# First chunk of w_in for q ahead of the context: three groups of q before the context's keys

## The diff under test

The transfer of `win` chunk 0 is issued ahead of the second half of the rope tables and of the context. The groups of q for tiles 0, 1 and 2 run ahead of the context's keys; the first scores stand between the context's two value groups, outside of a step. So q has 13 steps, every later step is numbered one lower against its matmul group, and five groups of g carry attention instead of four. What hung on the numbering moves with it: the modulation chunks between q groups, the mixing (`MIX_AT`), the banks of g, and which engine copies.

```diff
@@ -278,21 +278,22 @@
 
         PAIRS = [(hk, t, p) for hk in range(2) for t in range(NT) for p in range(2)]
         NP = len(PAIRS)
-        Q_ADA = {(0, 4): 12, (1, 0): 13, (1, 4): 14}
+        Q_ADA = {(0, 6): 12, (1, 1): 13, (1, 4): 14}
         U_ADA = {1: 15, 5: 16, 9: 8, 13: 9}
         G_ADA = {6: 10, 10: 11, 13: 17}
         OUT_ADA = {(1, 3): 18, (2, 3): 19}
         KV_ROPE = {2: 7, 4: 8, 6: 9}
-        Q_STEPS = [(c, t) for c in range(2) for t in range(NT)][1:]
+        MIX_AT = {5: 0, 6: 1, 8: 2, 10: 3, 12: 4, 14: 5}
+        Q_STEPS = [(c, t) for c in range(2) for t in range(NT)][3:]
 
         def q_step(c, t):
-            return c * NT + t - 1
+            return c * NT + t - 2
 
         def u_step(gi):
-            return 15 + gi
+            return 14 + gi
 
         def g_step(gi):
-            return 31 + gi
+            return 30 + gi
 
 
         GROUPS = [("out", 0, 7), ("out", 0, 2), ("out", 0, 3), ("out", 0, 4)]
@@ -434,10 +435,10 @@
                 e.dma_start(out=wt("ada", 3)[:, 4 * i:4 * i + 4, :],
                             in_=w_ada[3][:, i * 2048:(i + 1) * 2048].rearrange("p (k n) -> p k n", k=4)).then_inc(*d_wp[i].up(0))
             rope_tables(0, 4, d_ropa)
+            load_w("win", 0)
+            rope_tables(4, NH, d_ropb)
             for k0, k1 in ((0, 8), (8, 14), (14, 16)):
                 e.dma_start(out=CTG[k0], in_=ctxT[k0 * 128:k1 * 128, :].rearrange("(k p) t -> p k t", p=128)).then_inc(*d_ctx[k0].up(0))
-            rope_tables(4, NH, d_ropb)
-            load_w("win", 0)
             e.dma_start(out=WST, in_=w_sT.rearrange("p (a b) -> p a b", a=8)).then_inc(*d_ws.up(0))
             e.dma_start(out=NEG, in_=masks.rearrange("p (a b c) -> p a b c", a=3, b=2)).then_inc(*d_neg.up(0))
             e.dma_start(out=BB, in_=b_s.partition_broadcast(128)).then_inc(*d_bs.up(0))
@@ -553,20 +554,13 @@
             kv_last(9, PSB[7])
             k_flip(1, PSB[1])
             k_flip(2, PSB[2])
-            te.wait_ge(*s_hct.at(9))
-            te.wait_ge(*v_hct.at(15))
-            te.wait_ge(*v_kvs.at(3, 9))
-            for hk in range(2):
-                mm(PSB[6 + hk][:, 0:256], [(kv_w[:, k, hk * 128:(hk + 1) * 128], HCT[k]) for k in range(16)]).then_inc(*t_ck.up(hk))
-            k_flip(3, PSB[3])
-            k_flip(4, PSB[4])
             te.wait_ge(*landed("win", 0))
-            te.wait_ge(*s_kt.at(0))
-            mm(PSB[0], [(HT[k][:, 128:256], wt("win", 0)[:, k, :]) for k in range(16)]).then_inc(*t_q.up(0, 0))
-            k_flip(5, PSB[5])
-            for tb in range(2):
-                te.wait_ge(*s_kt.at(2 + tb))
-                mm(PSB[2 + tb][:, 0:256], [(HCT[k][:, tb * 128:(tb + 1) * 128], kv_w[:, k, 256:512]) for k in range(16)]).then_inc(*t_cv.up(tb))
+            for t in range(3):
+                if t == 0:
+                    te.wait_ge(*v_kvs.at(3, 9))
+                te.wait_ge(*s_kt.at(t))
+                mm(PSB[t], [(HT[k][:, (t + 1) * 128:(t + 2) * 128], wt("win", 0)[:, k, :]) for k in range(16)]).then_inc(*t_q.up(0, t))
+                k_flip(3 + t, PSB[3 + t])
 
 
             def q_flip(c, t):
...
@@ -639,41 +633,61 @@
                 if 0 <= k - 1 < NP:
                     p_flip(2 * (k - 1) + 1)
 
+
             MAINS = [PSB[6], PSB[7]]
+
+            def ctx_values(tb):
+                mm(MAINS[1 - tb][:, 0:256], [(HCT[k][:, tb * 128:(tb + 1) * 128], kv_w[:, k, 256:512]) for k in range(16)]).then_inc(*t_cv.up(tb))
+
             te.wait_ge(*s_kt.at(5))
             q_flip(0, 0)
+            te.wait_ge(*s_hct.at(9))
+            te.wait_ge(*v_hct.at(15))
+            for hk in range(2):
+                te.wait_ge(*v_rab.at("q", 0, hk))
+                mm(PSB[hk][:, 0:256], [(kv_w[:, k, hk * 128:(hk + 1) * 128], HCT[k]) for k in range(16)]).then_inc(*t_ck.up(hk))
             te.wait_ge(*s_qt.at(0, 0))
+            q_flip(0, 1)
+            ctx_values(0)
+            te.wait_ge(*v_rab.at("q", 0, 2))
+            te.wait_ge(*s_kt.at(3))
+            te.wait_ge(*s_kc.at(1))
+            te.wait_ge(*d_neg.at(0))
+            scores(0)
+            te.wait_ge(*s_qt.at(0, 1))
+            q_flip(0, 2)
+            ctx_values(1)
+            te.wait_ge(*s_qt.at(0, 2))
             k_flip(6, PSB[5], 768)
-            te.wait_ge(*d_neg.at(0))
-            te.wait_ge(*s_kc.at(1))
-            te.wait_ge(*s_vc.at(1))
             for c, t in Q_STEPS:
                 k = q_step(c, t)
                 w = wt("win", c)
                 if (c, t) == (1, 0):
                     te.wait_ge(*landed("win", 1))
-                if k >= 2:
-                    te.wait_ge(*v_rab.at("q", *Q_STEPS[k - 2]))
-                    if Q_STEPS[k - 1] in Q_ADA:
-                        te.wait_ge(*v_mt.at(Q_ADA[Q_STEPS[k - 1]]))
-                flipped = (0, 1) if k == 1 else divmod(k - 1, NT)
+                if k <= 2:
+                    te.wait_ge(*s_vc.at(k - 1))
+                else:
+                    te.wait_ge(*v_rab.at("q", *Q_STEPS[k - 3]))
+                    if Q_STEPS[k - 2] in Q_ADA:
+                        te.wait_ge(*v_mt.at(Q_ADA[Q_STEPS[k - 2]]))
+                flipped = divmod(k, NT)
 
                 def mid():
-                    if k == 1:
-                        te.wait_ge(*s_kt.at(6))
-                        q_flip(*flipped)
-                    elif k > 2:
+                    if k > 2:
                         te.wait_ge(*v_ot.at(k - 3))
                         q_flip(*flipped)
                     if k - 2 in KV_ROPE:
                         te.wait_ge(*s_qt.at(*flipped))
                         k_flip(KV_ROPE[k - 2], PSB[5], 768)
                     if (c, t) in Q_ADA:
-                        te.wait_ge(*v_rab.at("q", *Q_STEPS[k - 1]))
+                        te.wait_ge(*v_rab.at("q", *Q_STEPS[k - 2]))
                         ada(Q_ADA[c, t], MAINS[(t + 1) % 2])
 
                 def before_pv():
-                    te.wait_ge(*s_qt.at(*(flipped if k > 2 else (0, 1))))
+                    if k == 2:
+                        te.wait_ge(*s_kt.at(6))
+                    else:
+                        te.wait_ge(*s_qt.at(*flipped))
                     if k - 2 in KV_ROPE:
                         te.wait_ge(*s_kt.at(KV_ROPE[k - 2]))
                 step(k, MAINS[t % 2], [(HT[kk][:, (t + 1) * 128:(t + 2) * 128], w[:, kk, :]) for kk in range(16)], mid, before_pv, t_q.up(c, t))
@@ -729,20 +743,20 @@
                     te.wait_ge(*landed("win", 5 + half))
                 w = wt("win", 5 + half)
                 pairs = [(HT[kk][:, (t + 1) * 128:(t + 2) * 128], w[:, kk, :]) for kk in range(16)]
-                if gi in (2, 3):
-                    i = gi - 2
+                if gi in (3, 4):
+                    i = gi - 3
                     te.wait_ge(*s_exp.at(2 * NP - 2 + i))
                     mm(PSB[2 * i], [(ONESB, WST[:, 4 * i:4 * i + 4, :].rearrange("p a b -> p (a b)"))]).then_inc(*t_bb.up(i))
-                if gi < 4:
+                if gi < 5:
                     if gi < 2:
                         te.wait_ge(*v_ur.at(14 + gi))
                     else:
                         te.wait_ge(*s_gg.at(gi - 2))
                     step(g_step(gi), MAINS[gi % 2], pairs, lambda: None, lambda: None, t_g.up(gi))
                 else:
-                    if gi in (4, 6):
-                        te.wait_ge(*v_bb.at(4 * (gi - 4) // 2 + 3))
-                    elif gi >= 8:
+                    if gi in (6, 8):
+                        te.wait_ge(*v_bb.at(7 if gi == 6 else 3))
+                    elif gi >= 9:
                         te.wait_ge(*s_gg.at(gi - 4))
                     mm(PSB[gi % 4], pairs).then_inc(*t_g.up(gi))
                     if gi - 2 in G_ADA and G_ADA[gi - 2] // 4 == 2:
@@ -751,14 +765,14 @@
                         else:
                             te.wait_ge(*v_gate.at(10))
                         gate_row(G_ADA[gi - 2], PSB[7])
-                if half == 0 and t >= 2:
-                    if t == 2:
+                if gi in MIX_AT:
+                    if gi == 5:
                         te.wait_ge(*v_pt.at(2 * NP - 1))
                         te.wait_ge(*v_ot.at(NP - 1))
-                    mix(t - 2, 4)
+                    mix(MIX_AT[gi], 4)
                 if gi in G_ADA:
                     if gi == 6:
-                        te.wait_ge(*s_gg.at(2))
+                        te.wait_ge(*s_gg.at(4))
                     else:
                         te.wait_ge(*v_mt.at({10: 10, 13: 11}[gi]))
                     ada(G_ADA[gi], PSB[6])
...
@@ -896,16 +910,14 @@
                 act(KT[:, :, t * 128:(t + 1) * 128], pb.bitcast(BF16)[:, c0:c0 + 256].rearrange("p (h q) -> p h q", h=2),
                     AF.Copy).then_inc(*s_kt.up(t))
 
-            for t in range(3):
+            for t in range(4):
                 k_copy(t, PSB[t])
-            for hk in range(2):
-                s.wait_ge(*t_ck.at(hk))
```

(54 more changed lines are left out.)

## What the kernel has to compute

```python
h_ctx = modulate(ctx, mod_c[:, 0], mod_c[:, 1])
k_ctx, v_ctx = context_kv(h_ctx, w_in[l])          # h_ctx @ w_in[:, 1024:1536]
h = modulate(x, mod[:, 0], mod[:, 1])
q, k, v, u, g = split_projection(h @ w_in)         # 1024, 256, 256, 1024, 1024 columns
q = axial_rope(q, rope)
k = axial_rope(k, rope)
attn = windowed_attention(q, k, v, k_ctx, v_ctx, sink)
gm = chunk_spatial_gate(u, g, gln_g, gln_b, w_s, b_s)
mix = jnp.concatenate([attn, gm], axis=-1) @ w_out
x = layer_norm(ALPHA * x + mod[:, 2] * mix, ln1_g[l], ln1_b[l])
ff = squared_relu_mlp(modulate(x, mod[:, 3], mod[:, 4]), w_ff1[l], w_ff2[l])
x = layer_norm(ALPHA * x + mod[:, 5] * ff, ln2_g[l], ln2_b[l])
```

## Where the time went without the edit

| | |
|---|---|
| time, median of 3 | 1493.79 us (1493.69 to 1494.39) |
| the profiled execution: time, span of its slowest core | 1494.42 us, 1492.7 us |
| TensorE matmuls busy | 1351.6 us, 91% of the span |
| VectorE, ScalarE busy | 646.1 us (43%), 340.6 us (23%) |
| chain that ended last | TensorE 83%, DMA 8%, VectorE 2%, issue 2% |
| ScalarE's table loads | 35, 1.283 us each |
| mean granted TensorE clock | 0.972 |

### Profiler output for the unedited kernel

How to read it: one execution, slowest core, us unless ns; L and a number is a source line. 1 busy time by engine, 2 the same in 40 slices (tenths; PEclk the granted TensorE clock), 3 DMA queues, 4 the chain that set the end, 5 groups by cost and what they waited for, 6 DMA issues and landing times.

```text
span 1492.7 us, 21505 instructions; the slowest of 8 cores (1487.7 to 1492.7 us)
## 1 busy us (share of the span) xinstructions
PE 1351.6 (91%) x8102; PEld 653.6 (44%) x8102; DVE 646.1 (43%) x1147; ACT 340.6 (23%) x596; POOL 55.0 (4%) x101
## 2 busy tenths in 40 slices
PE   0345699999999999999999999999999999999996
PEld 0122355666544445444444444444444444444442
DVE  0011467777675675832333222343212443112677
ACT  0100256656562017311000111000111000111332
POOL 2012000000000000000000000000000000000000
PEclk9956899999999999999999999999999999999998
DMA  9999998677869994599424425335335335349222
GB/s 183 202 202 199 209 169 143 120 126 126 174 136 199 220 180 82 92 166 166 86 57 92 78 57 99 71 59 108 60 64 106 57 71 98 57 78 161 100 85 85
DMA packets 23044, 180.02 MB, mean 121 GB/s; under 512 B 3168, under 2 KB 7520, under 8 KB 12448
## 3 DMA queue, kind: packets, MB, share of 16 engines
q0 software_dynamic: 15824, 155.42, 57.2%
q1 hardware_dynamic: 7120, 23.23, 4.8%
HBM read 311.26 MB, written 8.39 MB: 214 GB/s over the span
## 4 chain that ended last, share of the span: by engine, by line
PE 83%; DMA 8%; DVE 2%; issue 2%; another core or an unknown queue 2%; ACT 1%; POOL 0%; DVEq 0%; ACTq 0%; POOLq 0%
PE ps L456 39%; PE psd L456 37%; DMA regW<-w_in 3%; DMA regW<-w_ada 3%; DMA regW<-w_ff 2%; PE ps L462 2%; PE ps L619 1%; PE ps L469 1%; DVE regC L1088 1%; PE psd L598 1%; ACT regD L872 0%; PE ps L481 0%; DVE regD L1088 0%; PE ps L491 0%
## 5 line engine op out<-in xcount | busy, mean ns | idle before, releaser
L456 PE MATMUL ps<-regC,regW 128*128 128x512 bf16 (+1 forms) x1104 | 243.2, 378 | 1.8 <-DVE regC L1093 1.8
L456 PE MATMUL psd<-regC,regW 128*128 128x512 bf16 x1040 | 230.0, 379 | 2.4 <-DMA regW<-w_ff 1.7
L456 PEld LDWEIGHTS ps<-regC,regW 128*128 128x128 bf16 x1104 | 108.3, 98 | 130.8 <-issue 4.5
L456 PEld LDWEIGHTS psd<-regC,regW 128*128 128x128 bf16 x1040 | 101.5, 98 | 126.0 <-issue 4.7
L872 ACT ACTIVATE regD<-psd 128x512 f32<-128x512 f32 x65 | 38.8, 597 | 509.0 <-PE psd L456 509.0
L456 PE MATMUL psd<-regW,regB 128*128 128x512 bf16 x512 | 121.5, 380 | 2.9 <-DMA regW<-w_ff 2.9
L456 PE MATMUL psd<-regW 128*128 128x512 bf16 x512 | 122.1, 382 | 0.0
L1088 DVE TENSOR_TENSOR regW<-regD 128x512 bf16<-128x512 f32 x64 | 44.3, 692 | 179.8 <-ACT regD L872 179.8
L1088 DVE TENSOR_TENSOR regD<-ps,regD 128x512 f32<-128x512 f32 x82 | 56.5, 690 | 134.5 <-PE ps L456 132.9
L872 ACT ACTIVATE regD<-ps 128x512 f32<-128x512 f32 (+1 forms) x95 | 59.8, 629 | 209.7 <-PE ps L456 197.8
L456 PE MATMUL ps<-regW,regB 128*128 128x512 bf16 x448 | 105.8, 379 | 0.0
(11 more groups left out here) (143 smaller groups left out, 1373.7 us busy)
## 6 DMA issues: line engine op xcount, KB each, us to landing
regW<-w_ff POOLq DMA_DIRECT2D x31, 2048.0 KB, 14.6
regW<-w_ada POOLq DMA_DIRECT2D x23, 2048.0 KB, 25.1
regW<-w_in POOLq DMA_DIRECT2D x7, 2048.0 KB, 18.7
regA<-x_tm SPq DMA_DIRECT2D x8, 1024.0 KB, 25.4
regW<-w_out POOLq DMA_DIRECT2D x4, 2048.0 KB, 20.4
regC<-xT POOLq DMA_DIRECT2D x12, 640.0 KB, 37.6
y<-regA SPq DMA_DIRECT2D x7, 1024.0 KB, 3.9
regB<-xT POOLq DMA_DIRECT2D x4, 640.0 KB, 43.4
```

Source lines behind the costliest of these rows:

```text
L456: ins = te.matmul(out, lhsT=lhs, rhs=rhs, start=(first and i == 0), stop=(last and i == len(pairs) - 1))
```

## Expected

TensorE was taken to wait for data in front, 7.72 us for w_in's first chunk; a gain of about 6 us, less half to one for g, left net 5 to 5.5 us: 1488.6 us, range 1485.0 to 1492.8.

## On the chip

Run time stayed within half a per cent, up by 0.45%.

The changed kernel took 1499.76 us (median of 7 runs) where the kernel before took 1493.69 us on the same chip; the ratio is 1.0045, interval 1.0031 to 1.0059. Measured once more beside the last experiment, on another chip, it was 1504.5 us against 1498.39 us, ratio 1.0041 (1.0025 to 1.0058). These medians include a few runs in which the clock of a whole die was low; the ratios, and the means over runs given further down, leave them out. The profiled execution is among the faster ones: 1496.33 us, with a slowest core of 1494.5 us.

The account below looks back on a forecast made before the run.

Parts of the forecast that it names:

- The first chunk of w_in lands at 171 to 173: Front, w_in for q: queued ahead of context and second half of rope tables, it lands at 171 to 173, before 183.5.
- The context, now last, lands near 183: Front: context lands near 183 and is modulated; its keys start near 186, taking 3.7 us warm instead of 4.9.
- a late context: Front: context landing 9 us later than 183 turns 5.5 us gain into 3.5 us loss, some 1497 us; slower overall 0.07.
- The fourth q group starts at 196: Front, q: fourth group near 196, before 204.24 with one more attention step behind it, worth 2 us; gain about 6.
- What is gained ahead reaches the end: After the front: TensorE waits at most 1.6 us between 200 and 440, busy 98% from 600, so gain should last.
- For one more g group with attention, half a microsecond to one comes off: Groups of g: exponentials meet gelu once more on ScalarE, a 1.3 us table load; half a microsecond to one off.

Follow-up runs that it names:

- the last experiment: Changed kernel with VectorE's statistics of the first five g groups and their roots one group later, first mixing ahead of the sixth's statistics: 1493.51 us, ratio 0.9973.

## Looking back

### Why the prediction was wrong

It forecast 1488.6 us (1485.0 to 1492.8), faster by over 0.2% with a chance of 0.74; measured were 1499.76 us against 1493.69 us, ratio 1.0045. The kernel was slower.

**The main cause of the measured outcome:** with attention numbered one matmul group later, two groups of g instead of one run exponentials and gelu in turn on ScalarE, and VectorE, which works in program order, stands behind each gelu for the group's statistics while attention's copies and the first mixing lie finished behind it. TensorE then waits 7.4 us instead of 1.6 (VectorE's copies 2.9, exponentials 1.2, the scaling after them 0.2, mixing 3.1), and its clock falls to the lower level at those gaps, another 3 us. The stage from the first g group to the output projection grew from 72.5 to 84.2 us, 8.8 of it lost, 2.9 moved there from the front. The number that shows it: with nothing altered but the order of VectorE's calls in the first six g groups, the changed kernel took 1493.51 us where it took 1504.5 us unaltered on the same chip, and the ratio to the kernel before went from 1.0041 to 0.9973 (0.9962 to 0.9984).

Point by point:

- *The first chunk of w_in lands at 171 to 173 instead of 183.5.* Right in direction and too cautious: on the profiled core it had landed by 168.6, when the first q group began, held up by a rotated key and not by the transfer.
- *The context, now last, lands near 183, its keys start near 186 and take 3.7 us instead of 4.9.* Nearly right: the keys started at 183.25, took 3.65 us, and waited 0.5 us for the modulated context. The way to a slower kernel that the prediction named, a late context, did not happen, though it came near the measured time with its 1497 us; it was another cause.
- *The fourth q group starts at 196 instead of 204.24, with one attention step less behind it, worth 2 us; gain about 6.* **This term was more than twice what the runs show.** The start at 191.6 looks better than forecast, and the first g group began 10.3 us earlier in the one traced execution of each kernel (372.7 instead of 383.0, means of the cores). But 3.2 of those 10.3 us lie ahead of everything that the change moves on TensorE, and the runs do not bear the rest out. On a second chip, by the mean of the cores over the runs, the kernel with VectorE's calls reordered ended 4.2 us ahead of the kernel before, with 1.3 us more in the g groups. So about 5.5 us were gained in front, if the kernel before spends its 72.5 us in g there too, and less the 2.9 us of the moved attention step 2.6 us. A likely reason is in the trace of before: the 7.72 us of waiting for w_in on which the forecast rested were those of the slowest core; over the eight cores the wait was 1.7 to 9.0 us, 4.3 in the mean.
- *What is gained ahead reaches the end, since TensorE is busy 98% from 600 us on, and short of waits from 200 to 440.* **This step let the main thing through.** It holds for the stages that the change leaves alone: the part from the output projection on took 1034.6 instead of 1035.1 us. It says nothing of a stage whose order the change alters. The waits read there belonged to the old order.
- *For one more g group with attention, half a microsecond to one comes off.* **This is the term that failed**: about 9 us (8.8 in the first pair of traces, 8.5 on the second chip). The sum took one table load more on ScalarE, 1.3 us, as busy time, and hid most of it. In fact a table load, two exponentials, a table load and a gelu form one chain of 5 us (388.04 to 393.0 us on the profiled core); VectorE waits for its end, and TensorE for VectorE. The sign of it stood in the trace of before: the longest wait inside the g groups, 1.6 us ahead of P times V, was at the single place where exponentials stood between two gelus, and VectorE stood 3.33 us there (kernel before, TensorE and VectorE):

```profile
396.09 0.72 PE L619 MATMUL ps<-regA,regD 128*128 128x128 bf16 x10 [1.60 <-DVE regC L1221]
```
```profile
394.95 0.69 DVE L1305 BATCH_NORM_STATS2 regD<-regB 128x6 f32<-128x512 f32 x1 [3.33 <-ACT regB L872]
```
The change makes two such places, and takes one group out from between the first and the second mixing.

The two terms add up to what was measured on the second chip: 2.6 us gained, as read from the reordered kernel, and 8.5 lost make 5.9 us more, and over the runs the mean of the cores rose by 5.8 us (1491.25 to 1497.0), and the slowest core by 5.9. So the loss is not a matter of a wider spread between the cores.

For one switch of ScalarE's table, the Trainium skill, "ScalarE: Activation LUTs", What ACT_TABLE_LOAD costs, gives about 1283 ns for the load and a drain of about 1380 ns beside it. The trace agrees with the first (1.28 us, 391.11 to 392.39) and shows no such drain: the gelu starts at 392.40, and the load began 0.02 us after the last of the exponentials ended.

What stays open: why the first pair of traces shows so little of the loss. The changed kernel's traced execution was 1.9 us slower than the one of before, and the mean of its cores 0.9 us, while the ratio of all runs says 6.7 us (0.0045 of 1493.7). It is the fastest of the seven runs of the changed kernel, 3.4 us below their median, and it starts the second key's flip 3.2 us early; the kernel before was traced only once, so whether that comes from the execution or from that chip is not known.

### What to carry to other kernels

When a change shifts a pipeline against the stages that carry it, price its far end too: read which engines meet there in turn, and count a switch between two functions as a chain that others wait on, not as busy time. On an engine that works in order, put calls that wait for a slow producer behind those whose input is ready; here that order alone was worth 0.7%. A wait that occurs once in the old trace, at a place of which the change makes a second, is the first thing to look at, though not the whole price: here it was 1.6 us and the loss 8.8. And read a wait on all cores before it is counted as gain: the one removed here was 7.72 us on the slowest core and 4.3 us in the mean.

### What was not expected of the hardware

The fall of TensorE's clock is unsteady where the waits are not. In the changed kernel's first traced execution the waits of 1.24, 2.23, 1.49 and 1.64 us are the same to 0.02 us on all eight cores, yet with the first two the clock fell on some cores only (0.91 on five and 1.00 on three between 380 and 400 us), and with the last two on all (0.83 to 0.91 over 400 to 420). In the second traced execution of the same kernel, with the same waits to within 0.04 us, it fell on three cores with the first two and on seven with the last two. The eighth core kept the full clock throughout, and its g groups took 81.18 us where the other cores took 82.8 to 85.7. With matmuls in the gaps whose results nobody reads the clock stayed full on all cores and they took the same 81.2 us, 3 us less than the mean without. The level itself agrees with the Trainium skill, "TensorE: Matmul & The Clock Gate", What's actually happening: the clock is 2.4 GHz for a busy array and 1.2 GHz for an idle one, and no other level; the granted clock here was 1.00 up to 413.5 us and 0.50 from 414 to 418 us on the profiled core.
